# Sparse layer: queries, index queries and z of two blocks at a time by seven half products

## The diff under test

Queries, index queries and z become three groups of 512 columns. Each is computed for two blocks together by seven half products of 128x512 with 512x256, streamed through the delta layer's ring; keys, latents and index weights stay plain, from 264 resident columns. Sums of the weights for these columns are made by VectorE in the first 12 blocks of the delta layer (by 128 columns and 256 rows at a time) and go to DRAM; the delta layer's row sums go to DRAM too and are read back with the turned rows, one pair at a time. The class of the half products is split into a common part (`Halved`), the delta layer's (`DeltaIn`) and the sparse layer's (`SparseIn`).

```diff
+class SparseIn(Halved):
...
+        groups = [Group(self.raw, (a, a + 256), sums, 256 * g, 256, a != S_Z) for g, a in enumerate((S_IQ, S_Z, S_QB))]
+        self.counted(sem, "s", ring, groups, 1, 7 * (3 * BLOCKS // 2 - 1))
...
+    def load_pair(self, eng, m):
+        turned_d, sums_d = self.sources_d
+        if m:
+            eng.wait_ge(*self.made.upto(7 * self.group(m, 0) - 1))
+            eng.wait_ge(*self.plain_made.upto(2 * m - 1))
+        eng.dma_start(self.hT[:], turned_d[2 * m]).then_inc(self.rows_in.sem, 16)
+        eng.dma_start(self.row_sums, sums_d[m]).then_inc(self.rows_in.sem, 16)
+        eng.dma_start(self.hT_odd[:], turned_d[2 * m + 1]).then_inc(self.rows_in.sem, 16)
...
+    def wait_operands(self, pe, m, g, k):
+        if k == 0 and g == (0 if m else 1):
+            pe.wait_ge(self.rows_in.sem, 48 * (m + 1))
...
+    def tail_pieces(self, i):
+        if i < BLOCKS - 3:
+            return []
+        z, q = ([[(7 * g + k, u)] for k in range(7) for u in range(2)] for g in range(2))
+        if i == BLOCKS - 3:
+            return [[]] * 4 + z[0:8] + [[("plain", 0)], [], z[8] + z[9]]
+        if i == BLOCKS - 2:
+            return z[10:14] + q[0:8] + [[("plain", 1)], [], q[8] + q[9]]
+        return [[("latent", 0)] + q[10]] + q[11:14] + [[]] * 5 + [[("latent", 1)]]
...
 # delta layer, VectorE and SyncE
+            def sum_later(i, part):
+                w11, w12, w21, w22 = (later[:, n].rearrange("p k c -> p (k c)") for n in range(4))
+                if part == 0:
+                    dve.wait_ge(*later_in.upto(i))
+                    dve.tensor_tensor(w12, w12, w11, ALU.subtract).then_inc(*later_part.inc())
...
+                    if s == 3 and i < LATER_CHUNKS:
+                        sum_later(i, 0)
...
+            def load_later(i):
+                sp.wait_ge(*later_stored.before(i))
+                for n in range(4):
+                    sp.dma_start(later[:, n], nxt.quarter(i, *divmod(n, 2))).then_inc(later_in.sem, 16)
...
 # sparse layer: where the half products (group, number) stand
+        EVEN = dict(h0=((0, 0), (0, 1)), h1=((0, 2), (0, 3)), h2="plain", h3=((0, 4), (0, 5)), mixed=((0, 6),), turned=((1, 0),),
+                    early=((1, 1),), mid=((1, 2),), late=((1, 3),))
+        ODD = dict(h0="plain", h1=((1, 4), (1, 5)), h2=((1, 6), (2, 0)), h3=((2, 1), (2, 2)), mixed=((2, 3),), turned=((2, 4),),
+                   early=((2, 5),), mid=((2, 6),), late=())
...
 # SyncE
-                if i + 3 < BLOCKS:
-                    sp.wait_ge(*proj_ready.upto(i + 2))
-                    own.h_first.load(sp, i + 3)
+                numbers = numbers_of(i)
+                if numbers:
+                    own.follow(sp, numbers[0], numbers[-1] + 1)
+                if numbers and i % 2 and i + 3 < BLOCKS:
+                    own.load_pair(sp, (i + 3) // 2)
...
 # TensorE
                     if h == 0:
-                        project(i + 2, 0, (0, 1, 2))
+                        project(i, "h0")
                         if i and i != HELD + 1:
                             pe.wait_ge(*mix_ready.upto(i - 1))
-                    elif h == 1:
-                        project(i + 2, 0, (3,))
-                        project(i + 2, 1)
-                    elif h == 2:
-                        project(i + 2, 2, (0, 1))
                     else:
-                        project(i + 2, 2, (2, 3))
+                        project(i, f"h{h}")
...
-                        project(i + 2, 3, (0, 1))
+                        project(i, "mixed")
...
-                        project(i + 2, 3, (2, 3))
+                        project(i, "turned")
...
+                project(i, "early")
                 if i == HELD:
...
+                project(i, "mid")
...
                 mix(i, mixed, 2 * KT)
+                project(i, "late")
...
 # VectorE
+                    sums = {0: [(0, 0)], 1: [(0, 1)], 3: [(0, 2), (0, 3)]} if even else \
+                        {0: [(1, 1)], 1: [(1, 2), (1, 3)], 2: [(1, 4)], 3: [(2, 0)]}
+                    for g, n in sums.get(h, []) if groups else []:
+                        own.combine(dve, bank, groups[g], n)
...
+                for g, n in (((0, 4),) if even else ((2, 1), (2, 2))) if groups else ():
+                    own.combine(dve, bank, groups[g], n)
                 if searched:
                     choose(j)
...
+                for g, n in (((1, 0),) if even else ((2, 3), (2, 4))) if groups else ():
+                    own.combine(dve, bank, groups[g], n)
                 scores = scored[i + 2] if i + 2 < BLOCKS else 0
                 weigh(range(scores))
```

More of the change, by code:

```diff
@@ L95, in __init__ @@
         self.q = 1 - p
[L98 to L122, removed]
 class Angles:
@@ L136, in load, with __init__, source @@
         eng.dma_start(self.inv[:], inv_d).then_inc(self.loaded.sem, 16)
+class Group:
+    def __init__(self, raw, at, sums, sums_at, width, turned):
+        self.raw, self.at, self.sums, self.sums_at, self.width, self.turned = raw, at, sums, sums_at, width, turned
+        self.units = width // P if turned else 2
+    def source(self, kind):
+        if isinstance(kind, tuple):
+            hk, hc = kind
+            return self.raw[:, 4 * hk:4 * hk + 4, self.at[hc]:self.at[hc] + self.width]
+        return self.sums[:, kind, :, self.sums_at:self.sums_at + self.width]
@@ L139, with counted @@
 class Halved:
     KINDS = ((0, 0), 3, (1, 0), 0, 1, 2, (1, 1))
[L143 to L151, removed]
+    def counted(self, sem, name, ring, groups, skip, total):
+        self.ring, self.groups, self.skip, self.total = ring, groups, skip, total
+        self.ring_in = [Signal(sem(f"{name}_ring{n}")) for n in range(len(ring))]
@@ L153, in place, with take @@
+    def take(self, hT, second, sums):
         self.a11, self.a12, self.a21, self.a22 = hT[:, 0:512], hT[:, 512:D], second[:, 0:512], second[:, 512:D]
         self.s1, self.s2, self.s3, self.s4 = (sums[:, n, :] for n in range(4))
[L155 to L158, removed]
@@ L180, in load_rows @@
[L180 to L193, removed]
@@ L195, in units @@
-    def units(self, m):
-        return [(7 * (3 * m + g) + k, u) for g in range(3) for k in range(7) for u in range(self.UNITS[g])]
+        dst = self.ring[n % slots][:, 0:4 * grp.width].rearrange("p (k n) -> p k n", k=4)
+        eng.dma_start(dst, grp.source(self.KINDS[k])).then_inc(self.ring_in[n % slots].sem, 16)
     def unit(self, pe, bank, n, u):
         group, k = divmod(n, 7)
-        m, g = divmod(group, 3)
+        m, g = divmod(group + self.skip, 3)
+        grp = self.groups[g]
@@ L203, in unit @@
         if u == 0:
             pe.wait_ge(self.ring_in[n % len(self.ring)].sem, 16 * (n // len(self.ring) + 1))
[L205 to L208, removed]
+            self.wait_operands(pe, m, g, k)
+            if k == 0 and self.bank_waits(group, g):
+                pe.wait_ge(*self.added.upto(group - 1, 4))
@@ L209, in unit @@
+            if k == 1 and self.bank_waits(group, g):
+                pe.wait_ge(*self.added.upto(group - 1, 5))
             if k == 2:
@@ L234, in unit @@
                                  skip_group_check=True)
-        if u == self.UNITS[g] - 1:
+        if u == grp.units - 1:
             made.then_inc(*self.made.inc())
[L238 to L245, removed]
-    def frm(self, bank, group, k):
[L249 to L259, removed]
+    def frm(self, bank, group, k):
+        b, grp = bank[(group + k) % 2], self.groups[(group + self.skip) % 3]
+        return b[:, 0:grp.width].rearrange("p (a t) -> p a t", t=P) if grp.turned else b[:, 0:grp.width]
     def first(self, act, bank, group):
@@ L305, in combine, with wait_group, __init__, place @@
             dve.tensor_tensor(c12, c12, frm, ALU.add).then_inc(*self.added.inc())
+    def wait_group(self, eng, group):
+        eng.wait_ge(*self.copied.upto(group))
+        eng.wait_ge(*self.added.upto(group))
+class DeltaIn(Halved):
+    def __init__(self, sem, weights, sums, ring, rows, xb):
+        raw = weights.rearrange("(k p) n -> p k n", p=P)
+        self.sums, self.rows, self.xb, self.raw = sums, rows, xb, raw
+        groups = [Group(raw, (384 * g, QKV // 2 + 384 * g), sums[0], 384 * g, 384, True) for g in range(2)]
+        groups.append(Group(raw, (QKV, QKV + ZH), sums[1], 0, ZH, False))
+        self.counted(sem, "d", ring, groups, 0, 21 * BLOCKS // 2)
+        self.x_in = [Signal(sem(f"d_x_in{n}")) for n in range(2)]
+    def place(self, sem, hT, second, sums, cv, zba):
+        self.take(hT, second, sums)
+        self.cv, self.zba = cv, zba
+        self.turned, self.hT_ready = Signal(sem("turned"), 4), Signal(sem("hT_ready"), 4)
+        self.xsum, self.xdiff = Signal(sem("xsum"), 2), Signal(sem("xdiff"), 2)
+        self.signals(sem, "")
+    def bank_waits(self, group, g):
+        return g > 0
+    def wait_operands(self, pe, m, g, k):
+        if g == 0 and k == 0:
+            pe.wait_ge(*self.hT_ready.upto(m, 2))
+        if g == 0 and k == 1:
```

(218 more changed lines are left out.)

257 lines of the change are left out of this document (107 added, 150 removed).

## What the kernel has to compute

```python
proj = h @ w_in[layer]                       # h 2048x1024, w_in 1024x3792
(qkv_a, z_a, b_a, a_a, q_b, ckv, z_b, iq, ik, iw) = jnp.split(proj, list(SPLIT_OFFSETS), axis=-1)
o_a = gated_deltanet(qkv_a, z_a, b_a, a_a, ...)
o_b = dsa_sparse_attention(q_b, ckv, iq, ik, iw, ...)      # then * silu(z_b)
# in the attention, by blocks of 128 queries:
rel = jnp.einsum('bqhd,bsd->bqhs', iqb, ik)                 # 8 index heads of 64
score = jnp.einsum('bqh,bqhs->bqs', iwb, jax.nn.relu(rel))  # masked, then the 256 best keys
_, sel = lax.top_k(score, k_top)
logits = jnp.einsum('bqhr,bqkr->bqhk', qb, kv_sel) * R_KV ** -0.5 + bias
o = softmax(logits) @ kv_sel                                # 4 heads of 128; then w_uv, z, w_out
```

## Baseline

| | |
|---|---|
| median of three runs | 3947.33 us |
| the profiled execution | 3948.43 us, its span 3946.7 us |
| TensorE busy | 3770.0 us (96%) |
| weight loads | 2611.7 us (66%), beside the products |
| VectorE busy | 2639.0 us (67%) |
| ScalarE busy | 1415.3 us (36%) |
| GpSimd busy | 945.2 us (24%) |
| DMA | 469.89 MB, mean 119 GB/s |
| granted TensorE clock, mean | 0.987 |
| chain that ended last | TensorE 20%, VectorE 5%, ScalarE 3%; the largest lines L3041 5% (mixing), L2836 4% (projections) and L3156 3% (scores) |

### Its profile

The page is one execution under the profiler, slowest core; times in us unless marked ns, Lnnn a source line. Parts: engine busy times, 40 slices in busy tenths (PEclk is TensorE's granted clock), DMA queues, the critical chain, the costliest instruction groups (busy, mean ns, idle before and its releaser), DMA issues. The chain is left out here.

```text
span 3946.7 us, 59935 instructions
## 1 busy us (share of the span) xinstructions
PE 3770.0 (96%) x22882; PEld 2611.7 (66%) x22882; DVE 2639.0 (67%) x4914; ACT 1415.3 (36%) x3129; POOL 945.2 (24%) x574
## 2 busy tenths in 40 slices
PE   8999999999899999998999999988999999999987
PEld 5565565566566666665888888876666666666644
DVE  5566565565677777775466676664356777787885
ACT  1232232222111111112344444443344555665563
POOL 0354354344244333332122222212000000000000
PEclk9999999999999999999999999989999999999999
DMA  7433333333656655634855555540210000000000
GB/s 258 147 127 136 144 129 133 135 133 129 205 163 173 173 166 167 188 119 145 271 172 172 172 166 166 162 153 18 76 38 25 33 25 20 33 20 20 19 3 30
DMA packets 371745, 469.89 MB, mean 119 GB/s; under 512 B 125125, under 2 KB 274954, under 8 KB 371338
## 3 DMA queue, kind: packets, MB, share of 16 engines
q1 hardware_dynamic: 371466, 466.04, 36.3%
HBM read 417.52 MB, written 48.47 MB: 118 GB/s over the span
## 5 line engine op out<-in xcount | busy, mean ns | idle before, releaser
L447 PE MATMUL e_ps<-arena 128*128 128x386 f32 (+1 forms) x1960 | 654.4, 487 | 3.9 <-DMA arena<-l_w_in 1.8
L447 PEld LDWEIGHTS e_ps<-arena 128*128 128x128 f32 x1960 | 364.8, 191 | 248.9 <-issue 19.8
L447 PE MATMUL o_ps<-arena 128*128 128x320 f32 x1624 | 462.7, 436 | 16.5 <-PEq L67 3.9
L447 PEld LDWEIGHTS o_ps<-arena 128*128 128x128 f32 x1624 | 301.3, 191 | 147.0 <-issue 18.1
L3041 PE MATMUL s_ps<-s_w_out,arena 128*128 128x512 f32 x512 | 242.8, 612 | 0.0
L2836 PE MATMUL s_ps<-hT_in,arena 128*128 128x128 f32 x2016 | 235.9, 276 | 0.0
L2836 PEld LDWEIGHTS s_ps<-hT_in,arena 128*128 128x128 f32 x2016 | 232.0, 193 | 2.4 <-issue 1.4
L839 PE MATMUL e_ps<-e_w_out,e_gt 128*128 128x512 f32 x512 | 223.8, 595 | 0.0
L1411 PE MATMUL o_ps<-o_w_out,o_gt 128*128 128x512 f32 x512 | 222.3, 592 | 0.0
L3283 ACT ACTIVATE s_Lg<-s_ps 128x512 f32<-128x512 f32 (+3 forms) x304 | 145.8, 547 | 171.8 <-PE s_ps L3156 150.6
L3493 DVE SCALAR_TENSOR_TENSOR s_acc<-s_Lg,arena,s_acc 128x512 f32<-128x512 f32 (+3 forms) x266 | 167.7, 680 | 54.0 <-ACT s_Lg L3283 49.9
(11 more groups left out here) (588 smaller groups left out, 7324.2 us busy)
## 6 DMA issues: line engine op xcount, KB each, us to landing
arena<-l_w_in SPq DMA_DIRECT2D x48, 1024.0 KB, 7.8
arena<-weight_sums SPq DMA_DIRECT2D x64, 768.0 KB, 5.7
arena<-w_in SPq DMA_DIRECT2D x48, 768.0 KB, 4.6
arena<-l_w_in SPq DMA_DIRECT2D x32, 1040.0 KB, 8.2
xb<-x SPq DMA_DIRECT2D x64, 512.0 KB, 7.1
arena<-l_w_in SPq DMA_DIRECT2D x16, 1544.0 KB, 9.1
arena<-l_w_in SPq DMA_DIRECT2D x16, 1280.0 KB, 7.7
arena<-weight_sums SPq DMA_DIRECT2D x32, 520.0 KB, 3.5
```

The source lines that it names most:

```text
L447: m = pe.matmul(bank[(g + k) % 2][:, 0:self.n], rows[:, kk * P:(kk + 1) * P], cols[:, kk, :], start=(kk == 0 and k in (0, 1, 4)), stop=(kk ...
```

## A guess before measuring

The prediction took TensorE to set the sparse layer's pace, with VectorE close behind. Its terms, 36 - 10 - 6 - 3 = 17 us saved from 3947.33 us, gave 3930 us, range 3908 to 3962.

## On the chip

Change in run time: +0.51%.

The changed kernel takes 3968.42 us (median of five runs, 3963.45 to 3971.82) against 3947.33 us: ratio 1.0051, 95% interval 1.0036 to 1.0066. It is 21 us slower.

The account below looks back on a forecast made before the run.

Parts of the forecast that it names:

- The amount saved, 40 us of TensorE: Sparse layer: seven half products for eight, with 5.3 us a pair saved, remove 40 us of TensorE over eight pairs.
- about 36 lie where TensorE is full: Sparse layer: of the 40 us removed, about 36 count, as TensorE is busy 193.6 us of 200.
- Shorter cover for the wait ahead of the first softmax, 3 us: Sparse layer: fewer products cover the wait for the first softmax, where TensorE already idles 2.28 us; 3 us lost.
- VectorE's sums, 10 us: Sparse layer: fifteen added sums a pair, 0.415 us each, 44 us over seven pairs; 10 us taken off for them.
- The strongest way to the other side, 3973 us: Four heads' stretch: VectorE bounds it, its 44 us count in full, half of 36 us kept: 3973 us; slower overall 0.33.
- Waiting for rows, 6 us: Sparse layer: a pair's 2 MB of rows takes 12 us, early blocks cover it less; 6 us lost in all.
- The weight sums in the delta layer, about 20 us of VectorE: Delta layer: about 20 us of VectorE beside TensorE busy 198.99 us of 200; should vanish.

## Looking back

### Why the prediction was wrong

The prediction was 3930 us, faster by 17; the kernel takes 3968 us, slower by 21 (ratio 1.0051). The main cause is where the work left and where it went. A sparse block is taken here in three stretches: the four heads, the turn (turning the mixed rows), and the rest (mixing, index scores, next logits). Over thirteen blocks the heads and the turn lost 55 us of TensorE's busy time and became only 17 us shorter, as another chain, the search for the threshold on VectorE and ScalarE, took over there. The rest received 34 us and became 44 us longer, as two or three half products per block now stand ahead of the index scores and the next logits. Cutting 46 us of products in the heads left the time at 3976 us; cutting the same amount in the rest gave 3933 us, 37 us less by the ratios to the kernel before.

- *The amount saved, 40 us of TensorE.* Right as arithmetic: seven for eight, by rows of the kernel before. TensorE's busy time fell by 31 us in the profile.
- *"about 36 lie where TensorE is full".* This is the step that failed. It took 193.6 us busy of 200, a mean over stages, as the sign that TensorE sets the pace and goes on setting it. In the kernel before, TensorE did hold 221 of the 412 us of the heads in the chain of work that ended last, 106 of them projections. But a second chain was about as long: passes of VectorE and ScalarE, one after the other, that search for the threshold. As the projections shrank, that chain took over (VectorE and ScalarE hold 313 us of 417, before 174), TensorE's idle time ahead of the softmax's transposes there rose from 4.6 to 19.5 us, and the heads lasted 417 us instead of 412. That the search binds them in the changed kernel is shown by making one ScalarE pass in two a second time: 63 us in all cost 51 us. Why the heads are longer by 5.6 us, and not merely no shorter, is open; 4 us of it lie in the four blocks whose mean granted clock there was 0.94 to 0.96, where it was 1.00 before.
- *Where the products went.* The prediction has no term for this. In one block the first scores came 9.5 us after the turning in place of 5.8, and the logits 3.75 us after the last scores in place of 1.9. Over thirteen blocks the rest grew by 44 us. The turn, with half of z gone, shrank by 23 us for 39.5 us of products, for there a half product in each block waits, 14 us in all, for a sum that VectorE makes behind the search. Moving one product per pair behind the logits took about 6 us off, too little for its interval to show, but with the idle time gone in the trace.
- *Shorter cover for the wait ahead of the first softmax, 3 us.* Too small. TensorE's idle time ahead of a block's first softmax transposes rose from 5.0 to 18.4 us over thirteen blocks.
- *VectorE's sums, 10 us.* The price of one was right (409 to 423 ns for 128x256, 415 predicted) and the size of the term fair: with the sums made twice the kernel took some 12 us longer, for 44 us of sums.
- *The strongest way to the other side, 3973 us: VectorE's sums lengthen the heads in full, and shorter products leave idle time.* Its time is near partly by luck. The idle time came, but the sums do not lengthen the heads (418.1 us with the sums made twice, 417.2 with them once); the price of products put ahead of scores and logits is not in it.
- *Waiting for rows, 6 us.* None was seen: no wait of TensorE in the sparse layer names a DMA, though DMA moved 90 GB/s there (from 2800 us on) in place of 24.
- *The weight sums in the delta layer, about 20 us of VectorE.* They cost TensorE nothing, as said (199.22 us busy of 200 with VectorE up from 140.6 to 153.9). Their size was too low: from 1900 to 2800 us VectorE was busy 622.7 us in place of 575.5.
- *An earlier begin.* In the profiled runs the first sparse block begins at 2778.7 us, before at 2786.3. This is no more than the spread between runs: the kernel with products cut in the heads has the same program up to there and begins at 2786.0.

The Trainium skill, page "Perfetto Trace Analysis", section "Identifying the Most-Contended Engine", has the engine of highest occupancy optimized first, and judges TensorE's headroom not by the busy share of its products but by MFU (the share of its peak rate that the products use) and the busy share of its weight loads. In the kernel before, the products were busy 96%, the weight loads 66%, and VectorE 67%: the 96% was no measure of what less work on TensorE would give, and 46 us less of it in the heads gained nothing. The same page's "Optimization Strategy" says that a kernel can have several regimes in which the most-contended engine changes. In this trace the chain changes so and the busy time does not: in the kernel after VectorE and ScalarE hold 313 of the 417 us of the heads in the chain and 111 of the 489 us of the rest, while TensorE is the busiest engine in both (368 and 459 us).

### What to carry to other kernels

Saved work is worth something only up to the next limit of the stretch it leaves, and moved work costs what the stretch it enters is bound by; that an engine is 96% busy does not tell how close behind it the next limit stands. Before taking work out of a stretch, look for a second chain of about the same length: if two other engines hand work to each other there, one after the other, less work on the busy engine becomes idle time. Work that only has to be done some time should stand behind whatever starts such a chain, not ahead of it; here moving one such product took about 6 us off, which is not clear of the noise.

### What the runs showed of the hardware that was not expected

A chain that goes back and forth between ScalarE and VectorE can set the pace while neither is full and TensorE is busier than both: in the heads of the changed kernel TensorE was busy 368 us of 417, VectorE 339 and ScalarE 284. Making a ScalarE pass of that chain twice came back at 51 us of 63; making VectorE's 105 sums twice, at 12 us of 44. And though DMA moved 90 GB/s in the sparse layer in place of 24, no wait of TensorE there names a DMA.
